# Attention scores of two heads on separate 64-row halves of the matrix array, with the banks of the attention stage dealt out anew

**Trace summary.** One profiled execution on the slowest core, in us unless ns is written; L12 is line 12 of the kernel. 1 busy time (PEld: TensorE's weight loads), 2 busy tenths in 40 slices (PEclk: granted clock), 3 DMA queues, 4 the chain that ended last, 5 costly groups with the idle time before them and its releaser, 6 DMA issues.

```text
span 2439.1 us, 28467 instructions
## 1 busy us (share of the span) xinstructions
PE 1746.4 (72%) x12518; PEld 1059.0 (43%) x12518; DVE 680.3 (28%) x1069; ACT 546.2 (22%) x773; POOL 0.2 (0%) x4
## 2 busy tenths in 40 slices
PE   7999866565555999984676757579898566666664
PEld 7978722121211987860222323168788422222221
DVE  5476400000001657530251111065555300000001
ACT  4455200000001446420111212043433210000000
POOL 0000000000000000000000000000000000000000
PEclk9999977788888999988888889689898688888888
DMA  8424799999999631579999999943314399999996
GB/s 309 146 70 173 284 364 409 409 409 409 409 409 403 236 119 70 214 265 406 409 406 404 406 406 404 408 176 128 137 38 171 145 410 410 410 410 410 410 409 238
DMA packets 226729, 747.62 MB, mean 307 GB/s; under 512 B 5952, under 2 KB 18496, under 8 KB 226112
## 3 DMA queue, kind: packets, MB, share of 16 engines
q1 hardware_dynamic: 226624, 746.06, 78.7%
HBM read 744.99 MB, written 1.05 MB: 306 GB/s over the span
## 4 chain that ended last, share of the span: by engine, by line
DMA 45%; PE 39%; SPq 5%; DVE 5%; ACT 4%; issue 2%; DVEq 0%; ACTq 0%
PE bank L632 18%; DMA ring<-w_expert_down 14%; DMA ring<-w_expert_up 13%; DMA ring<-moe_w_down 7%; SPq L2538 5%; DMA ring<-w_expert_gate 5%; DMA ring<-moe_w_up 4%; PE bank L635 4%; PE bank L684 3%; PE bank L706 3%; PE bank L853 2%; PE bank L659 1%; DMA ring<-w_in 1%; PE bank L715 1%; PE bank L643 1%
## 5 line engine op out<-in xcount | busy, mean ns | idle before, releaser
L684 PE MATMUL bank<-ring,arena 128*32 128x512 f32 x3072 | 456.1, 731 | 324.6 <-DMA ring<-w_expert_up 145.9
L706 PE MATMUL bank<-ring,arena 128*32 128x512 f32 x1536 | 255.4, 801 | 193.8 <-DMA ring<-w_expert_down 123.6
L684 PEld LDWEIGHTS bank<-ring,arena 128*32 128x32 f32 x3072 | 96.5, 124 | 655.5 <-DMA ring<-w_expert_up 215.9
L632 PE MATMUL bank<-arena_parts,ring_parts 128*128 128x256 f32 x1376 | 325.1, 292 | 6.1 <-DVE ring_parts L2402 6.1
L632 PEld LDWEIGHTS bank<-arena_parts,ring_parts 128*128 128x128 f32 x1376 | 239.2, 194 | 12.7 <-DVE ring_parts L2402 6.3
L1330 ACT ACTIVATE arena<-bank 128x512 f32<-128x512 f32 (+1 forms) x162 | 92.6, 599 | 632.8 <-PE bank L696 454.2
L706 PEld LDWEIGHTS bank<-ring,arena 128*32 128x32 f32 x1536 | 49.3, 132 | 379.9 <-DMA ring<-w_expert_down 182.2
L1812 DVE TENSOR_TENSOR arena<-arena,bank 128x512 f32<-128x512 f32 x24 | 15.8, 686 | 694.2 <-PE bank L684 694.2
L632 PE MATMUL bank<-arena_parts 128*128 128x256 f32 x800 | 183.7, 287 | 15.8 <-DVE hnT_parts L1960 8.0
L632 PE MATMUL bank<-ring_parts 128*128 128x256 f32 x768 | 156.0, 294 | 15.3 <-DVE hnT_parts L2229 5.7
L632 PE MATMUL bank<-hnT_parts,ring_parts 128*128 128x256 f32 x544 | 155.0, 285 | 0.0
(11 more groups left out here) (322 smaller groups left out, 2039.8 us busy)
## 6 DMA issues: line engine op xcount, KB each, us to landing
ring<-w_expert_gate SPq DMA_DIRECT2D x64, 2048.0 KB, 23.3
ring<-w_expert_up SPq DMA_DIRECT2D x64, 2048.0 KB, 23.9
ring<-w_expert_down SPq DMA_DIRECT2D x64, 2048.0 KB, 23.9
ring<-w_in SPq DMA_DIRECT2D x34, 2048.0 KB, 9.1
ring<-moe_w_gate SPq DMA_DIRECT2D x32, 2048.0 KB, 23.6
ring<-moe_w_up SPq DMA_DIRECT2D x32, 2048.0 KB, 23.4
ring<-moe_w_down SPq DMA_DIRECT2D x32, 2048.0 KB, 23.7
ring<-ada_w SPq DMA_DIRECT2D x12, 2048.0 KB, 8.9
```

Of the source, the lines that this page charges most:

```text
L632: last = pe.matmul(out[:, n * S:(n + 1) * S], w[:, k, n * P:(n + 1) * P], x[:, k, :], start=first, stop=final)
L684: last = pe.matmul(banks[bank0 + f][32 * e:32 * e + 32, :], x_slots[:, c, 32 * e:32 * e + 32], w[:, k, e, f * 512:(f + 1) * 512], start=c ...
L706: last = pe.matmul(banks[4 + d][32 * e:32 * e + 32, :], hidT[:, f, 32 * e:32 * e + 32], w[:, e, d * 512:(d + 1) * 512], start=f == 0, stop ...
```

**Old kernel.**

- median of 3 runs: 2440.55 us (2435.35 to 2441.56)
- the profiled execution, its time: 2440.86 us
- its span from first to last instruction: 2439.1 us
- TensorE busy: 1746.4 us (72%)
- VectorE busy: 680.3 us (28%)
- ScalarE busy: 546.2 us (22%)
- mean granted clock of TensorE: 0.876
- memory traffic: 747.62 MB, 307 GB/s over the span

**Computes.**

```python
h = h + hybrid_mixer(rmsnorm(h, norm_mix[l]), ...)
h = h + expert_choice_ffn(rmsnorm(h, norm_ffn[l]), ...)   # 16 experts, 32 tokens each
```

```python
s = einsum(q, k) * dh ** -0.5 + bias;  p = exp(s - m) / denom;  o = einsum(p, v)
merged = g0 * (o_dilated @ w_branch_a) + g1 * (o_window @ w_branch_b)
return merged @ w_out
```

**Change tried.** Scores: each head's score becomes a product of its own, with 64 rows, 128 output partitions and 256 columns; head 0 uses rows 0 to 63, head 1 rows 64 to 127, and they write to two banks. Two scores follow each other on the bank pairs 4, 5 and 6, 7. Keys are kept without zeros in half the columns; the two zero fills go, and the copies of the dilated keys out of their bank become one of 128 partitions rather than two of 64. Gates and transposes share banks 1, 2 and 3 in rotation. Outputs of both attentions go to bank 0 alone, so `win_out(w)` now waits for `win_low(w - 1)` rather than `win_low(w - 2)`, and VectorE does `win_low(w - 2)` ahead of `win_scores(w + 2)` and `gate_low` rather than behind them. The sum of squares of part j of the second norm is issued behind output job j + 2 rather than j + 1 (part 2 behind the last job and part 1). Tiles behind the keys in the working store move to lower addresses.

```diff
-        k_dil = piece(12 * S).rearrange("p (c t) -> p c t", c=12)
+        k_dil = piece(6 * S).rearrange("p (c t) -> p c t", c=6)
-        k_win = piece(8 * S).rearrange("p (c t) -> p c t", c=8)
+        k_win = piece(WIN_KV * S).rearrange("p (c t) -> p c t", c=WIN_KV)
...
+                pair, turn = [0], [0]
+                def scores(step, q, k):
+                    pair[0] ^= 1
+                    for h in range(2):
+                        out = take(4 + 2 * pair[0] + h, "dve", step)
+                        rows = slice(h * HD, (h + 1) * HD)
+                        last = pe.matmul(out[:, 0:S], q[rows], k[rows], start=True, stop=True)
+                    last.then_inc(pe_done, pe_p.mark(step))
+                def next_bank():
+                    turn[0] += 1
+                    return 1 + turn[0] % 3
                 def gate(n):
                     unit, _, step = GATE_JOBS[n]
-                    out = take(2 + n % 2, "act", step)
+                    out = take(next_bank(), "act", step)
...
-                def scores(step, q, k):
-                    flip["s"] ^= 1
-                    out = take(4 + flip["s"], "dve", step)
-                    pe.matmul(out[:], q, k, start=True, stop=True).then_inc(pe_done, pe_p.mark(step))
                 def turned(step, of):
-                    flip["p"] ^= 1
-                    out = take(6 + flip["p"], "act", step)
+                    out = take(next_bank(), "act", step)
...
                 def dil_out(sp):
-                    out = to_act(f"o dil {sp}")
+                    out = take(0, "act", f"o dil {sp}")
...
                 def win_out(w):
                     pe.wait_ge(act_done, act_at(f"t win {w} 1", loops))
-                    if w >= 2:
-                        pe.wait_ge(dve_done, dve_at(f"o win {w - 2}", loops))
-                    out = to_act(f"o win {w}")
+                    if w:
+                        pe.wait_ge(dve_done, dve_at(f"o win {w - 1}", loops))
+                    out = take(0, "act", f"o win {w}")
...
                     job(len(IN_JOBS) + n, merged_high, merged_low)
-                    if n > 4:
-                        sum_squares_part("norm2", squares, n - 5, norm_bank, "squares2")
+                    if n > 5:
+                        sum_squares_part("norm2", squares, n - 6, norm_bank, "squares2")
+                sum_squares_part("norm2", squares, 2, norm_bank, "squares2")
                 ada_unit(2)
                 sum_squares_part("norm2", squares, 3, norm_bank, "squares2")
...
-                dve.memset(k_dil, 0.0).then_inc(dve_done, dve_p.mark("k_dil zero"))
-                dve.memset(k_win, 0.0).then_inc(dve_done, dve_p.mark("k_win zero"))
-                dve.wait_ge(dve_done, dve_at("k_win zero", loops))
...
                 def biased(step, name, table, qh, slope, row):
-                    bank = bank_s()
+                    pair[0] ^= 1
                     dve.wait_ge(pe_done, pe_at(step, loops))
                     for h in range(2):
                         last = dve.scalar_tensor_tensor(row(h), dist(table, qh), slope(h),
-                                                        bank[:, h * S:(h + 1) * S], ALU.mult, ALU.add)
+                                                        banks[4 + 2 * pair[0] + h][:, 0:S], ALU.mult, ALU.add)
...
-                            c = 2 * (i - 3)
-                            for r in range(2):
-                                rows = slice(r * HD, (r + 1) * HD)
-                                last = dve.tensor_copy(k_dil[rows, 2 * c + r:2 * c + r + 3:2, :], bank[rows, :, :])
+                            last = dve.tensor_copy(k_dil[:, 2 * (i - 3):2 * (i - 3) + 2, :], bank)
...
                 for w in range(pairs):
                     win_probs(w)
+                    if w >= 2:
+                        win_low(w - 2)
                     if w + 2 < pairs:
                         win_scores(w + 2)
                     if DC + w + GATE_BUFS < len(GATE_JOBS):
                         gate_low(DC + w + GATE_BUFS)
-                    if w >= 2:
-                        win_low(w - 2)
```

More of the change, by code:

```diff
@@ L865, in dil_scores @@
                         c = 2 * g + sp
-                        scores(f"s dil {sp} {qh} {g}", q_dil[:, c, qh * P:(qh + 1) * P], k_dil[:, 2 * c:2 * c + 2, :])
+                        scores(f"s dil {sp} {qh} {g}", q_dil[:, c, qh * P:(qh + 1) * P], k_dil[:, c, :])
                 def dil_turn(sp, qh):
@@ L890, in win_scores @@
                     for qh in range(TH):
-                        scores(f"s win {w} {qh}", q_win[:, w, qh * P:(qh + 1) * P], k_win[:, 2 * kv:2 * kv + 2, :])
+                        scores(f"s win {w} {qh}", q_win[:, w, qh * P:(qh + 1) * P], k_win[:, kv, :])
                 def win_turn(w):
@@ L1436, in gate_high_part, with next_bank @@
                        .then_inc(act_done, act_p.mark(f"gate high {n}"))
+                turn = [0]
+                def next_bank():
+                    turn[0] += 1
+                    return banks[1 + turn[0] % 3]
                 def gate(n):
@@ L1443, in gate @@
                     act.wait_ge(pe_done, pe_at(GATE_JOBS[n][2], loops))
-                    act.activation(gates[:, n, :], banks[2 + n % 2][:, 0:S], ACT.Identity, bias=par[:, at:at + 1])\
+                    act.activation(gates[:, n, :], next_bank()[:, 0:S], ACT.Identity, bias=par[:, at:at + 1])\
                        .then_inc(act_done, act_p.mark(GATE_JOBS[n][2]))
@@ L1489, in _ @@
                             copy(step, v_dil[:, :, JOB * n:JOB * n + JOB] if kind == "v_dil" else v_win, two(bank_a()))
[L1490 to L1494, removed]
                 def exps(step, col, row):
@@ L1511, in dil_turn @@
                         out = probT_dil[:, :, g, :].rearrange("p h (k q x) -> p h k q x", k=TH, q=TH)[:, :, :, qh, :]
-                        copy(f"t dil {sp} {qh} {g}", out, bank_p()[:].rearrange("p (h k x) -> p h k x", h=2, k=TH))
+                        copy(f"t dil {sp} {qh} {g}", out, next_bank()[:].rearrange("p (h k x) -> p h k x", h=2, k=TH))
                 def dil_out(sp):
-                    copy(f"o dil {sp}", o_dil[:, sp, :], bank_a()[:, 0:S])
+                    copy(f"o dil {sp}", o_dil[:, sp, :], banks[0][:, 0:S])
                 pairs = WIN_HEADS // 2
@@ L1527, in win_turn @@
                     for h in range(2):
-                        copy(f"t win {w} {h}", probT_win[:, w % WBUFS, h, :], bank_p()[:])
+                        copy(f"t win {w} {h}", probT_win[:, w % WBUFS, h, :], next_bank()[:])
                 def win_out(w):
-                    copy(f"o win {w}", o_high[:, w, :], bank_a()[:, 0:S])
+                    copy(f"o win {w}", o_high[:, w, :], banks[0][:, 0:S])
                 gate_high_part(2)
@@ L1981, in gate_low @@
                                       ALU.subtract).then_inc(dve_done, dve_p.mark(f"gate low {n}"))
[L1983 to L1987, removed]
+                pair = [0]
                 def biased(step, name, table, qh, slope, row):
-                    bank = bank_s()
+                    pair[0] ^= 1
                     dve.wait_ge(pe_done, pe_at(step, loops))
@@ L2041, in win_probs @@
                         probs(f" win {w} {qh}", 8 + 4 * w + 2 * qh, lambda h: prob_win[:, w % WBUFS, qh, h, 0:S])
-                out_bank = 1 + len([job for job in IN_JOBS if job[4] == "act"]) + DIL_SLOTS // 2
                 def win_low(w):
-                    bank = banks[(out_bank + w) % 2]
                     dve.wait_ge(act_done, act_at(f"o win {w}", loops))
-                    dve.tensor_tensor(o_low[:, w, :], bank[:, 0:S], o_high[:, w, :].bitcast(F32), ALU.subtract)\
+                    dve.tensor_tensor(o_low[:, w, :], banks[0][:, 0:S], o_high[:, w, :].bitcast(F32), ALU.subtract)\
                        .then_inc(dve_done, dve_p.mark(f"o win {w}"))
@@ L2059, in _ @@
                                 for r in range(2):
-                                    last = dve.tensor_copy(k_win[r * HD:(r + 1) * HD, 2 * kv + r:2 * kv + r + 5:4, :],
+                                    last = dve.tensor_copy(k_win[r * HD:(r + 1) * HD, kv:kv + 3:2, :],
                                                            bank[kv * HD:(kv + 1) * HD, :, :])
                         else:
-                            c = 2 * (i - 3)
-                            for r in range(2):
-                                rows = slice(r * HD, (r + 1) * HD)
-                                last = dve.tensor_copy(k_dil[rows, 2 * c + r:2 * c + r + 3:2, :], bank[rows, :, :])
+                            last = dve.tensor_copy(k_dil[:, 2 * (i - 3):2 * (i - 3) + 2, :], bank)
                         last.then_inc(dve_done, dve_p.mark(step))
```

1 line of the change is left out of this document (removed).

**Estimate beforehand.** TensorE bounds the attention's window part, transfers the expert tiles. Per layer 5.3 + 2.2 + 1.5 + 2.6 = 11.6; two layers and 0.2 make 23.4 us saved, so 2417 us, range 2408 to 2432.

**Outcome.** The kernel now needs 0.88% less time.

The changed kernel takes 2416.74 us (median of 4 runs, 2414.55 to 2419.15) against 2438.68 for the kernel before in the same comparison (median of 4): a ratio of 0.9912, 95% interval 0.9895 to 0.9928, some 22 us less. The forecast was 2417, from a sum of 23.4 us saved.

The account below looks back on a forecast made before the run.

Parts of the forecast that it names:

- Scores on halves: Window and dilated scores: the two 64-row halves run at the same time; 5.3 and 2.2 us saved a layer.
- The rival of halves in series: Scores: the halves run one after the other, saving near 2 us in all, 2439 us; chance 0.10.
- A drain that costs the tail of a pass: Score steps: 0.16 us on top of the gaps, about 0.3 more per step; sum some 7 us smaller.
- Bank rotation: Third transposes in each `dil_turn` wait less for ScalarE: 0.45 off long waits, 0.31 off short; 1.5 us a layer.
- One output bank: `win_out` waits for the low part of the output just before, with 2.6 us of slack: no cost.
- The slower rival: Window rounds: single output bank closes a loop, some 2.2 us for each of 16 rounds, 2464 us; chance 0.06.
- VectorE as the bound: Window rounds: VectorE falls behind 0.7 us a round, most window saving goes, 2427 to 2430 us; chance 0.10.
- Second norm: TensorE's 2.58 us wait for the first part's squares goes with the sum behind the next job; 2.6 saved a layer.
- The wait at `ya`: Attention's end: first `ya` product waits about 1 us longer, covered by `ya` 2's wait for VectorE; no cost.
- a granted clock below 1.00 in the attention: Attention in the new profile: listed as a sign that the prediction is wrong; no size given.

Follow-up runs that it names:

- padded keys: Changed kernel with zero-padded keys again, a score as two passes of 128 rows into the same two banks: 2429.62 us, ratio 0.9961.
- the one with both edits: Changed kernel with VectorE's split of gate 2 behind the first dilated scores and `ya` products in banks 4 to 7: 2403.71 us, ratio 0.9862.
- the last three changes: On the changed kernel: gate 2's split behind the first dilated scores, 2409.37 us; `ya` in banks 4 to 7, 2405.65; both, 2403.71.

**Why the prediction was right, step by step.**

**Scores on halves.** Forecast 5.3 in the window part and 2.2 in the dilated part, 7.5 a layer; measured together 6.9 (padded keys, second layer). The halves overlap, the passes start two by two 0.215 apart, the shape changes cost 0.2 to enter and 0.2 to leave (0.15 and 0.2 assumed). The rival of halves in series is refuted: two scores take 1.14, not 1.9. A drain that costs the tail of a pass on top of the gaps would have made the sum some 7 smaller; the round of 5.99 leaves 0.07 for it, not 0.3.

**Bank rotation.** Forecast 1.5; the waits fell by 0.49, 0.48 and twice 0.31, together 1.6, as the two traces show it. The rotation was not tried alone, but two runs bear it out: the padded keys and the kernel before with the norm's new order have the same order of sums and scores over all 128 rows, and differ mainly in the banks and the orders that hang on them; in the first layer, where neither lost the clock, their distances are 172.0 and 173.7. What remains hangs on ScalarE's gate read, as said.

**One output bank.** No wait, as forecast. The slower rival was named with the right loop, and it is real: with the low part in its old place, some 4 us later in VectorE's queue, it costs 9 to 10 us a layer, against a forecast bound of 35 in all: three rounds of a layer wait, not eight, and 3 to 4.5 us of the cost go with the clock. It is the reorder on VectorE that keeps it away, which the prediction gave as the evidence against it.

**VectorE as the bound.** The rival's price didn't come. VectorE has no idle time left in these rounds, but neither has TensorE (35.00 of 35.00 us): the idle 0.72 went with the round, as argued, and VectorE's turn of 5.82 stays just below TensorE's 5.99.

**Second norm.** This term was mis-sized: 2.6 forecast, 4.3 measured. The wait was read, but not the granted clock behind it. With the clock at 1.00 behind the same wait the term is 2.7 to 3.0.

**The wait at `ya`.** Forecast: 1 us longer and covered. In the first layer that holds to the hundredth (11.38 us from `win_out` to the next job, before and after). In the second the clock fell behind the longer wait, and it took 12.8. The cover itself was misread: `ya` 2 waited for VectorE only because its bank did, and with other banks the 2.3 us are gone.

**Waits made longer, clock lost.** Not in the sum. The prediction had named a granted clock below 1.00 in the attention as a sign of being wrong, and that sign came: about 1.5 a layer was lost, once behind the first scores, once at `ya`. The attention, from the first score to the job behind `ya`, is therefore 6.9 and 7.0 us shorter, where 9 was forecast. In all it is 6.9 + 1.6 + 4.3 - 1.5 = 11.3 a layer, beside the 11.2 and 11.3 of the traces. So the forecast of 11.6 came out through misses of opposite sign: 1.7 too little at the norm, against 0.6 too much at the scores and 1.5 of clock that was left out. That they cancel is luck; the halves, the banks and the norm's order are what the change gains by, as forecast.

**What stays open** is why the clock falls behind a given wait and not behind its like. Behind the first scores (1.88) it fell in the first layer of both executions of the changed kernel and in neither second layer; at `ya` (2.02) the other way round; with the old norm order it fell at `ya` in both layers, and behind neither the first scores nor the norm's wait. Over the kernel before and the runs above but the one with the low part late, it fell behind 11 of 22 such waits; in the one with the low part late behind 6 of 10. What the runs do show is that in these stretches it fell behind such waits alone: in the two kernels without such a wait, the one before with the norm's new order and the one with both edits, it stayed at 1.00 over the whole distance in both layers. Open, too, is what moves the rest of the time: between the layers the profiled executions take 597.3 to 602.5 us, behind the second router 1367.6 to 1375.7, and this was not traced. These stretches also hold what the last three changes gained beyond their distances.

**What to carry to other kernels.**

Products that used half of the array's rows ran two at a time here, with rows and a bank of its own for each half; count such products by rounds, and add some 0.2 us at each end for the change of shape. When banks are halved, the order in the reader's queue becomes the price: here one line's place was worth 17 to 19 us. Before costing a wait of about 2 us on TensorE, read the granted clock of the 4 us behind it, and before calling a wait covered, ask whether the cover is itself a bank that another could stand in for.

**What the hardware showed that was not expected.**

A wait of 1.88 to 2.58 us on TensorE in the mixers was in 11 of 22 cases (and in 6 of 10 more in the run with the low part late) followed by some microseconds in which the granted clock was partly at the 1.2 GHz level; the stretches of 4 us shown above have 0.57 to 0.67. Such a fall cost 1.4 to 1.8 us where layers or runs with and without it can be compared (a `ya` product took 5.37 instead of 3.69 us, a job 7.55 instead of 6.03). No wait up to 1.42 us in the same stretches was followed by one.
